# Keys of the first four blocks taken tile by tile, and the last result pieces cut 384 and 128 wide, in a one-layer attention and linear-attention kernel

## The chip, the cores and the metric

The kernel runs on the 8 cores of one Trainium2 chip. Each core computes 256 of the 2048 tokens; nothing is exchanged between cores. The metric is the device time in microseconds of the slowest core.

## The reference

One layer on x (2048 x 1024, float32) with a condition vector c:

- mod = silu(c) @ ada_w + ada_b gives shift, scale and gate, 1024 numbers each; h = rms_norm(x) * norm_g * (1 + scale) + shift.
- h @ w_in gives the columns of two branches. Branch A is attention over a window of two chunks of 64 tokens, with a sink per head. Branch B is gated linear attention: the state of a chunk is the decayed sum over all earlier tokens of key times value, and the decay comes from 16 low-rank columns.
- out = (sigmoid gates * branches, each projected to 1024) @ w_out; x + gate * out; a last rms_norm times final_norm_g.

So a core needs, for its 256 tokens, the keys (256 columns) and low-rank columns (16) of all 2048 tokens up to its own: 272 columns for 16 blocks of 128 tokens.

## The kernel before, in words

Each engine has its own program, written out by hand; they meet at semaphores. Weights and activations are split into a high and a low part of a rounded float32 format (declared F32R), and a product is three matmuls (`three`, line 546): high by high, high by low, low by high. Some products take plain float32 operands instead.

**The start (up to about 65 us).** SyncE (line 452 on) issues nearly all loads on one queue, in program order: tables, the rows of block 0, the key weights `wkz_raw` in two halves, the eight 512 KB tiles of the scale part of ada_w (tiles 0 and 1 are one load on ScalarE's queue), rows of blocks 1 to 3, eight tiles of the shift part with rows of blocks 4 and 5 among them, small constants, and then columns and rows of later blocks, some of which wait for semaphores.

VectorE multiplies each scale tile with silu(c) and sums (`dot_c`, line 1029; `scale_of`, line 1033), which gives `gscale`, one column per tile. ScalarE scales the key weights with it (`scaled_key_weights`, line 1552, plain float32; `key_weights_high`, line 1597, F32R high part; VectorE makes the low part, `key_weights_low`, line 1045). TensorE turns the rows of blocks 0 to 5 (`block_turn`, line 558), ScalarE copies them out (`block_copy`, line 1546), and TensorE multiplies them with the scaled weights (`keys_plain`, line 569): 8 tiles k per block, each one plain float32 product of 272 columns, which the trace shows as two records. Tile k waits for `wkz_scaled_ready` k + 1. Between them stand `identity_products`, which compute nothing that is read.

The shift part enters as one row: `shift_of` (line 1052) gives shift, `key_shift` (line 609) multiplies it with the key weights, and VectorE copies the row (`kz_row`, line 1210). `keys_read` (line 1146) then takes the keys of a block out of PSUM with the token's norm factor (`rms_first`, line 1097, for the first four blocks before; `seed_first` and `square` on ScalarE feed it) and adds `kz_row`. The low-rank columns go through `za_transpose`, `low_rank_high`, `low_rank`, `decay_logits`, `log_terms`, `log_decay`, `decay_sums`, `weights` and `weighted_keys`, and then `outer(0)` (line 663) starts the sum over blocks. Blocks 6 and 7 are multiplied as split products by `keys` (line 581), placed between those steps. Their columns are loaded by `cols` (line 420), whose splits are `cols_high` (line 1559) and `cols_low` (line 1072).

**The middle.** From `outer(0)` on, TensorE runs the blocks' keys and outer products (`scan_step`), then the projections of the core's own tokens, branches, gates and merge, with the weights streamed in quarters.

**The end.** The output projection is made in the pieces of the list `PIECES` (line 64): half i of the tokens, first column, width. For each piece TensorE runs 24 products (8 tiles by three, `own_fill` "out", line 899; `by_token`, line 722: 128x128 weights from the activations, `width` moving columns from w_out), VectorE multiplies by the gate row and adds x (`residual`, line 1411), ScalarE sums squares (`piece_squares`, line 1857), and GpSimd multiplies by final_norm_g (line 539). `final_norm` (line 1437), `final_seed` and `second_half` (lines 1864 and 1872) scale and store a half. VectorE's order at the end is `residual(3)`, `final_norm(0)`, `mean_begins(3)`, `residual(4)`, `final_norm(1)`.

## Time and profile before

| what | value |
|---|---|
| time before, median of 3 runs | 333.71 us (333.4, 333.71, 352.8) |
| profiled execution, its own time | 333.35 us |
| its span, slowest core (core 5) | 331.6 us |
| spans of the eight cores | 329.7 to 331.6 us |
| mean granted TensorE clock of the cores | 0.990 (core 2) to 0.998 |
| TensorE, VectorE, ScalarE, GpSimd busy | 94%, 65%, 52%, 6% |
| moved by DMA | 59.30 MB, mean 179 GB/s |

The profile is of core 5 unless another is named. Times in it are us from the start of the span. An entry in square brackets at the end of a timeline row is the idle time of the engine just ahead of it and what ended it. PEld is TensorE's weight load. Matmul ends are modelled, so the pace of matmuls is read from their starts: a row with "xN" covers N records from its start to its last end.

### The profile page before, as it was taken

How to read it: one execution, taken by the hardware profiler on the slowest of the kernel's cores; microseconds unless marked ns; L12 is line 12 of the kernel's file. 1: busy time of each engine (PE TensorE's matmuls, PEld its weight loads, DVE VectorE, ACT ScalarE, POOL GpSimd, SP SyncE). 2: the span in 40 equal slices, each digit the busy share in tenths (PEclk: the TensorE clock that was granted, in tenths of full speed). 3: DMA queues.
4: the chain of work that ended last, by engine and by line, in shares of the span. 5: the costliest groups of instructions: out<-in, count | busy, mean ns of one | idle time of the engine just before them, and what ended most of it. 6: DMA issues, size and time to landing. Idle time of an engine off the chain costs nothing.

```text
span 331.6 us, 4690 instructions; the slowest of 8 cores (329.7 to 331.6 us)
## 1 busy us (share of the span) xinstructions
PE 310.8 (94%) x1756; PEld 246.5 (74%) x1756; DVE 215.0 (65%) x445; ACT 172.6 (52%) x324; POOL 19.3 (6%) x17
## 2 busy tenths in 40 slices
PE   3988989899999999999999999999999999999992
PEld 3966857755767666667998878887778888888792
DVE  2453887838597987965278495828476525677734
ACT  2456628768356563826252866416436447353423
POOL 0000000000000000000000112000000000243131
PEclk9999999999999999999999999999999999999999
DMA  6999994967956696000436260085364457967003
GB/s 155 306 322 317 327 325 155 254 252 223 306 162 232 164 327 208 0 2 0 112 143 211 90 209 2 0 253 160 123 229 151 168 190 229 242 226 245 10 0 127
DMA packets 16618, 59.30 MB, mean 179 GB/s; under 512 B 1954, under 2 KB 2132, under 8 KB 16468
## 3 DMA queue, kind: packets, MB, share of 16 engines
q1 hardware_dynamic: 16036, 57.44, 54.6%
q10 hardware_dynamic: 560, 1.57, 1.7%
q8 instruction: 14, 0.23, 0.3%
q14 instruction: 8, 0.07, 0.1%
HBM read 57.95 MB, written 1.05 MB: 178 GB/s over the span
## 4 chain that ended last, share of the span: by engine, by line
PE 58%; DMA 12%; DVE 11%; SPq 8%; ACT 7%; issue 3%; DVEq 0%; ACTq 0%
PE bank L548 15%; PE bank L550 14%; PE bank L549 14%; PE bank L677 6%; DMA xr_raw<-in_x_rows 6%; SPq L417 4%; DMA xt_raw<-in_x_cols 4%; DVE w_lo L1203 2%; DMA w_raw<-in_w_panels 2%; DVE gate_tiles L1031 1%; SPq L434 1%; PE bank L785 1%; SPq L466 1%; PE bank L659 1%; ACT xt_hi L1563 1%
## 5 line engine op out<-in xcount | busy, mean ns | idle before, releaser
L1203 DVE TENSOR_TENSOR w_lo<-w_raw,w_hi 128x1024 fp32r<-128x1024 f32 x52 | 63.8, 1256 | 29.4 <-ACT w_hi L1595 29.2
L1595 ACT ACTIVATE w_hi<-w_raw 128x1024 fp32r<-128x1024 f32 x52 | 52.6, 1053 | 8.0 <-DMA w_raw<-in_w_panels 8.0
L548 PE MATMUL bank<-w_hi,h_hi 128*128 128x512 f32 x112 | 44.9, 401 | 0.0
L550 PE MATMUL bank<-w_hi,h_lo 128*128 128x512 f32 x112 | 43.8, 391 | 0.0
L549 PE MATMUL bank<-w_lo,h_hi 128*128 128x512 f32 x112 | 43.7, 390 | 0.0
L677 PE MATMUL bank<-xr_raw,kd 128*128 128x512 f32 x64 | 28.8, 592 | 0.0
L548 PEld LDWEIGHTS bank<-w_hi,h_hi 128*128 128x128 f32 x112 | 21.0, 188 | 4.7 <-issue 0.7
L550 PEld LDWEIGHTS bank<-w_hi,h_lo 128*128 128x128 f32 x112 | 21.0, 188 | 4.6
L549 PEld LDWEIGHTS bank<-w_lo,h_hi 128*128 128x128 f32 x112 | 21.1, 188 | 4.0
L677 PEld LDWEIGHTS bank<-xr_raw,kd 128*128 128x128 f32 x64 | 11.6, 190 | 11.6 <-issue 11.5
L548 PE MATMUL bank<-h_hi,w_hi 128*128 128x256 f32 (+1 forms) x64 | 19.2, 300 | 0.0
L550 PE MATMUL bank<-h_hi,w_lo 128*128 128x256 f32 (+1 forms) x64 | 18.5, 289 | 0.0
L549 PE MATMUL bank<-h_lo,w_hi 128*128 128x256 f32 (+1 forms) x64 | 18.5, 289 | 0.0
L1031 DVE SCALAR_TENSOR_TENSOR ada_scale<-ada_scale,c_silu 128x1024 f32<-128x1024 f32 x8 | 9.7, 1223 | 11.8 <-DMA ada_scale<-in_ada_t 7.2
L519 POOL TENSOR_TENSOR gt_lo<-gt_plain,gt_hi 128x512 fp32r<-128x512 f32 x4 | 5.1, 1280 | 201.7 <-ACT gt_hi L1736 201.7
L548 PE MATMUL bank<-wkz_hi,xt_hi 128*128 128x272 f32 x56 | 16.6, 297 | 0.1
L550 PE MATMUL bank<-wkz_hi,xt_lo 128*128 128x272 f32 x56 | 16.2, 289 | 0.0
L549 PE MATMUL bank<-wkz_lo,xt_hi 128*128 128x272 f32 x56 | 16.1, 288 | 0.0
L548 PE MATMUL bank<-w_hi,m_hi 128*128 128x512 f32 (+1 forms) x40 | 14.2, 355 | 0.2 <-DVE m_lo L1408 0.2
L677 PE MATMUL bank<-xr_raw,kd_odd 128*128 128x512 f32 x32 | 14.4, 592 | 0.0
L550 PE MATMUL bank<-w_hi,m_lo 128*128 128x512 f32 (+1 forms) x40 | 13.9, 348 | 0.0
L549 PE MATMUL bank<-w_lo,m_hi 128*128 128x512 f32 (+1 forms) x40 | 13.9, 347 | 0.0
(259 smaller groups left out, 687.8 us busy)
## 6 DMA issues: line engine op xcount, KB each, us to landing
w_raw<-in_w_panels SPq DMA_DIRECT2D x52, 512.0 KB, 6.4
xr_raw<-in_x_rows SPq DMA_DIRECT2D x12, 512.0 KB, 10.6
gate_tiles<-in_ada_t SPq DMA_DIRECT2D x8, 512.0 KB, 8.9
xt_raw<-in_x_cols SPq DMA_DIRECT2D x7, 512.0 KB, 8.8
ada_scale<-in_ada_t SPq DMA_DIRECT2D x6, 512.0 KB, 16.7
ada_shift<-in_ada_t SPq DMA_DIRECT2D x6, 512.0 KB, 14.7
xt_raw_more<-in_x_cols SPq DMA_DIRECT2D x3, 512.0 KB, 13.0
h_raw<-in_x_own SPq DMA_DIRECT2D x1, 1280.0 KB, 8.9
```

Source lines behind the costliest of these rows:

```text
L417: sp.dma_start(dst[:, k:k + n, :], ada_t[8 * group + k:8 * group + k + n].rearrange("j p d -> p j d")).then_inc(loaded[i], 16)
L434: sp.dma_start(rows_of(s), x_rows[s]).then_inc(rows_landed(s)[0], 16)
L466: sp.dma_start(w_al_raw[at:at + n, :], w_alpha[0:n, :]).then_inc(consts_loaded, 16)
L519: T(gt_lo[:, 2 * t:2 * t + 2], gt_plain[:, 2 * t:2 * t + 2], gt_hi[:, 2 * t:2 * t + 2].bitcast(F32), ALU.subtract).then_inc(gt_ready, 1)
L548: mm(o, a_hi, b_hi, start=start, stop=False)
L549: mm(o, a_hi, b_lo, start=False, stop=False)
L550: return mm(o, a_lo, b_hi, start=False, stop=stop)
L659: mm(c_acc[:], later_r[:], part, start=p == 0 and part is hi, stop=False, skip_group_check=True)
L677: last = mm(o, kd_of(p)[:, i, a], rows_of(s)[:, b], start=s == 0, stop=s == PREFIX - 1)
L1031: V.scalar_tensor_tensor(tile, tile, 0.5, c_silu[:], ALU.mult, ALU.mult, accum_out=mod[:, at:at + 1]).then_inc(done, 1)
L1203: V.tensor_tensor(w_lo[:, r], w_raw[:, r], w_hi[:, r].bitcast(F32), ALU.subtract).then_inc(w_ready, 1)
L1595: A(w_hi[:, q % RING], w_raw[:, q % RING], ACT.Copy).then_inc(w_hi_ready, 1)
```

## The change

Four things are different.

1. SyncE's order: rows of block 1 before scale tiles 2 and 3; rows of blocks 2 to 5 among the scale tiles and ahead of all shift tiles; the shift tiles last.
2. TensorE's order: each weight tile is multiplied with all blocks that are turned, as it comes; the identity products after `block_turn(0)` are cut from 20 to 6; all of blocks 0 to 5 and the whole `key_shift` stand ahead of the wait for the constants; `keys(6)` and `keys(7)` are cut up anew around the steps of the decay.
3. VectorE and ScalarE follow: all `key_weights_low` ahead of all `shift_of`; `rms_first` takes the six early blocks at once, after the last `shift_of`; `masks` moves into `log_decay(0)`; the high part of a key-weight tile is made right after its scaled form; squares of blocks 1 to 5 come later.
4. The last two pieces of the output are 384 and 128 columns wide instead of 256 and 256.

```diff
-PIECES = ((0, 0, 512), (1, 0, 512), (0, 512, 512), (1, 512, 256), (1, 768, 256))
+PIECES = ((0, 0, 512), (1, 0, 512), (0, 512, 512), (1, 512, 384), (1, 896, 128))
...
-RMS_FIRST = 4
-RMS_ORDER = [2, 3, OWN, *range(4, OWN)]
+RMS_FIRST = 6
+RMS_ORDER = [3, OWN, *range(4, OWN)]
...
             rows(0)
             sp.dma_start(wkz_raw[:, :4, :], wkz_in[:, :4, :]).then_inc(wkz_loaded[0], 16)
+            rows(1)
             ada(ada_scale, 1, scale_loaded, 1)
             ada(ada_scale, 1, scale_loaded, 2)
-            rows(1)
             sp.dma_start(wkz_raw[:, 4:, :], wkz_in[:, 4:, :]).then_inc(wkz_loaded[1], 16)
-            for i in range(3, len(ADA_TILES)):
-                ada(ada_scale, 1, scale_loaded, i)
             rows(2)
+            ada(ada_scale, 1, scale_loaded, 3)
+            ada(ada_scale, 1, scale_loaded, 4)
             rows(3)
+            ada(ada_scale, 1, scale_loaded, 5)
+            ada(ada_scale, 1, scale_loaded, 6)
+            rows(4)
+            rows(5)
             ada(ada_shift, 0, shift_loaded, 0)
...
-            ada(ada_shift, 0, shift_loaded, 1)
-            rows(4)
-            for i in range(2, len(ADA_TILES)):
+            for i in range(1, len(ADA_TILES)):
                 ada(ada_shift, 0, shift_loaded, i)
-            rows(5)
             cols(6)
...
             keys_plain(0, (0, 1))
-            identity_products(8)
             block_turn(1)
-            identity_products(6)
-            keys_plain(0, (2, 3))
-            keys_plain(1, range(4))
-            keys_plain(0, (4, 5))
-            keys_plain(1, (4, 5))
-            block_turn(2)
-            for k in (6, 7):
+            keys_plain(1, (0, 1))
+            for k in (2, 3):
                 keys_plain(0, (k,))
                 keys_plain(1, (k,))
+            block_turn(2)
+            keys_plain(2, range(4))
+            for s in range(3):
+                keys_plain(s, (4,))
+            for s in range(3):
+                keys_plain(s, (5,))
             block_turn(3)
-            keys_plain(2, range(KB))
-            keys_plain(3, range(KB))
-            key_shift((0, 1, 2))
+            keys_plain(3, range(6))
+            for s in range(4):
+                keys_plain(s, (6,))
             block_turn(4)
-            keys_plain(4, range(KB))
-            key_shift((3, 4, 5))
+            for s in range(4):
+                keys_plain(s, (7,))
+            keys_plain(4, range(4))
+            block_turn(5)
+            keys_plain(4, range(4, KB))
+            keys_plain(5, range(KB))
+            key_shift(range(6))
             key_shift((6, 7))
-            block_turn(5)
-            keys_plain(5, range(2))
             pe.wait_ge(consts_loaded, 16 * CONSTS)
             za_transpose(0)
-            keys_plain(5, range(2, 5))
+            keys(6, range(1))
             decay_logits(0)
-            keys_plain(5, range(5, KB))
+            keys(6, range(1, 6))
             za_transpose(1)
-            keys(6, range(4))
+            keys(6, range(6, KB))
+            keys(7, range(4))
             decay_logits(1)
-            keys(6, range(4, KB))
             pe.wait_ge(masks_ready, 1)
-            keys(7, range(2))
+            keys(7, range(4, 7))
             decay_sums(0)
             za_transpose(2)
-            keys(7, range(2, KB))
+            keys(7, range(7, KB))
             outer(0)
...
-            shift_of(0)
-            shift_of(1)
             for i in range(len(ADA_TILES)):
                 key_weights_low(i)
+            for i in range(len(ADA_TILES)):
+                shift_of(i)
             dve.wait_ge(consts_loaded, 16 * CONSTS)
-            shift_of(2)
             rms_first()
-            for i in range(3, len(ADA_TILES)):
-                shift_of(i)
...
             low_rank_weights_low()
+            cols_low(6)
+            low_rank(0)
             keys_read(2)
             keys_read(3)
-            low_rank(0)
-            cols_low(6)
-            masks()
-            low_rank(1)
-            log_decay(0, lambda: rms_pair(2))
             cols_low(7)
+            log_decay(0, lambda: (low_rank(1), masks()))
             keys_read(4)
             keys_read(5)
...
             block_copy(0)
             scaled_key_weights(0)
+            key_weights_high(0)
             block_copy(1)
-            scaled_key_weights(1)
-            scaled_key_weights(2)
+            for i in (1, 2):
+                scaled_key_weights(i)
+                key_weights_high(i)
             square(0)
+            block_copy(2)
+            for i in (3, 4):
+                scaled_key_weights(i)
+                key_weights_high(i)
+            block_copy(3)
+            for i in (5, 6):
+                scaled_key_weights(i)
+                key_weights_high(i)
+            block_copy(4)
             square(1)
...
-            square(4)
-            square(5)
-            block_copy(5)
-            seed_pair(2)
+            block_copy(5)
+            for s in range(2, EARLY):
+                square(s)
+            seed_first()
+            low_rank_weights()
+            cols_high(6)
             low_rank_high(0)
-            cols_high(6)
+            cols_high(7)
             log_terms(0)
             low_rank_high(1)
-            cols_high(7)
             log_decay_high(0)
```

## Rows read from the trace of the kernel before

**Rows 1.** The page: busy time and share of the span, by engine

```profile
PE 310.8 (94%) x1756; PEld 246.5 (74%) x1756; DVE 215.0 (65%) x445; ACT 172.6 (52%) x324; POOL 19.3 (6%) x17
```

**Rows 2.** Windows, core 5: engines' busy time, clock, DMA share, GB/s

```profile
20.00:30.00 10.00, 8.37 (x45) 6.38 (x44) 5.68 (x12) 6.78 (x15) 0.00 (x0) 1.00 1.00 318
...
150.00:200.00 50.00, 50.00 (x350) 43.51 (x349) 33.43 (x72) 27.38 (x59) 2.55 (x2) 1.00 0.40 127
```

**Rows 3.** Timeline of TensorE, core 5, the start

```profile
28.24 1.09 PE L566 MATMUL bank<-tables,xr_raw 128*128 128x128 f32 x8 [1.03 <-DMA xr_raw<-in_x_rows]
...
31.89 3.83 PE L576 MATMUL bank<-wkz_scaled,xt_raw 128*128 128x272 f32 x16
...
61.22 0.36 PE L548 MATMUL bank<-wkz_hi,xt_hi_more 128*128 128x272 f32 x1 [1.48 <-DVE xt_lo_more L1074]
...
65.22 3.60 PE L677 MATMUL bank<-xr_raw,kd 128*128 128x512 f32 x8
```

**Rows 4.** Timeline of ScalarE, core 5: last rows' landing, then a log step

```profile
49.35 1.06 ACT L1570 ACTIVATE squares_early<-xr_raw 128x1024 f32<-128x1024 f32 x1 [5.85 <-DMA xr_raw<-in_x_rows]
...
60.20 0.63 ACT L1625 ACTIVATE lscr<-lscr 128x512 f32<-128x512 f32 x1
```

**Rows 5.** Timeline of ScalarE, core 7: the same landing

```profile
47.96 1.06 ACT L1570 ACTIVATE squares_early<-xr_raw 128x1024 f32<-128x1024 f32 x1 [4.06 <-DMA xr_raw<-in_x_rows]
```

**Rows 6.** Timeline of VectorE, core 5, the start

```profile
42.44 0.17 DVE L1065 TENSOR_SCALAR small<-small 128x4 f32<-128x4 f32 x1
...
47.74 1.22 DVE L1031 SCALAR_TENSOR_TENSOR ada_shift<-ada_shift,c_silu 128x1024 f32<-128x1024 f32 x1
...
49.98 0.44 DVE L1210 COPY kz_row<-bank 128x272 f32<-128x272 f32 x1 [0.82 <-PE bank L613]
50.45 0.91 DVE L1148 SCALAR_TENSOR_TENSOR kz<-bank,small,kz_row 128x272 f32<-128x272 f32 x2
...
54.93 1.23 DVE L1074 TENSOR_TENSOR xt_lo<-xt_raw,xt_hi 128x1024 fp32r<-128x1024 f32 x1 [1.12 <-ACT xt_hi L1563]
...
63.57 0.88 DVE L1174 SCALAR_TENSOR_TENSOR kd<-kz,small,weight 128x256 f32<-128x256 f32 x2 [1.08 <-ACT weight L1638]
```

**Rows 7.** Timeline of TensorE, core 2

```profile
25.66 2.26 PE L576 MATMUL bank<-wkz_scaled,xt_raw 128*128 128x272 f32 x6 [2.07 <-ACT wkz_scaled L1557]
```

**Rows 8.** Windows of core 2 (the clock is the third number from the end)

```profile
27.00:28.00 1.00, 1.00 (x5) 0.58 (x4) 0.78 (x3) 0.09 (x2) 0.00 (x0) 0.50 1.01 324
...
30.00:31.00 1.00, 1.00 (x6) 0.84 (x5) 0.00 (x0) 1.00 (x4) 0.00 (x0) 1.00 0.92 278
```

**Rows 9.** Timeline of TensorE, core 5: other shapes, then the last three pieces

```profile
8.62 3.77 PE L607 MATMUL bank<-tables 128*128 128x128 f32 x30
...
169.89 0.95 PE L738 MATMUL bank<-tables,la_own 128*128 128x2 f32 x8
...
311.37 0.39 PE L549 MATMUL bank<-w_lo,m_hi 128*128 128x512 f32 x1
...
319.33 0.28 PE L548 MATMUL bank<-w_hi,m_hi 128*128 128x256 f32 x1
...
324.96 0.28 PE L550 MATMUL bank<-w_hi,m_lo 128*128 128x256 f32 x1
```

**Rows 10.** Timeline of VectorE, core 5, the end

```profile
322.47 0.42 DVE L1419 TENSOR_TENSOR tmp<-bank,gate_row 128x256 f32<-128x256 f32 x1 [1.46 <-PE bank L550]
...
323.58 0.61 DVE L1444 SCALAR_TENSOR_TENSOR small<-small 128x1 f32<-128x1 f32 x1
...
324.89 0.15 DVE L1434 SCALAR_TENSOR_TENSOR small<-small 128x1 f32<-128x1 f32 x1
325.35 0.42 DVE L1419 TENSOR_TENSOR tmp<-bank,gate_row 128x256 f32<-128x256 f32 x1 [0.30 <-PE bank L550]
325.81 0.43 DVE L1421 TENSOR_TENSOR res<-res,tmp 128x256 f32<-128x256 f32 x1
```

**Rows 11.** Timeline of GpSimd, core 5, the end

```profile
323.43 0.74 POOL L539 TENSOR_TENSOR gate_a<-res,final_row 128x256 f32<-128x256 f32 x1 [1.05 <-DVE res L1421]
```

More of the change, by code:

```diff
@@ L1644, in _ @@
             scaled_key_weights(0)
+            key_weights_high(0)
             block_copy(1)
-            scaled_key_weights(1)
-            scaled_key_weights(2)
+            for i in (1, 2):
+                scaled_key_weights(i)
+                key_weights_high(i)
             square(0)
-            square(1)
-            for i in range(3, len(ADA_TILES)):
-                scaled_key_weights(i)
-            block_copy(2)
-            key_weights_high(0)
-            key_weights_high(1)
-            block_copy(3)
-            for i in range(2, len(ADA_TILES)):
-                key_weights_high(i)
-            square(2)
-            square(3)
+            block_copy(2)
[7 more added lines that the diff above has]
+            block_copy(4)
+            square(1)
+            block_copy(5)
+            for s in range(2, EARLY):
+                square(s)
             seed_first()
             low_rank_weights()
-            block_copy(4)
-            square(4)
-            square(5)
-            block_copy(5)
-            seed_pair(2)
+            cols_high(6)
             low_rank_high(0)
-            cols_high(6)
+            cols_high(7)
             log_terms(0)
             low_rank_high(1)
-            cols_high(7)
             log_decay_high(0)
```

## The prediction

> **What bounds the kernel now.** I read the page first, then a table of windows, then the timelines of TensorE, VectorE and ScalarE up to 66 us and from 311 us on. The page shows TensorE busy for 94% of the span [rows 1]; what it idles lies almost wholly ahead of 62 us and after 325 us. In 150 to 200 us it is busy for all of the 50 us at full clock, with DMA at 0.40 [rows 2]. At the start it is the other way round: in 20 to 30 us the DMA share is 1.00 at 318 GB/s and TensorE is busy for 8.4 of 10 us [rows 2]. So from `outer(0)` at 65.22 us [rows 3] to the last piece the kernel runs at TensorE's pace, and a start that reaches `outer(0)` x us earlier should end x us earlier. An edit before it counts by how it moves that one point; an edit of the last pieces counts in full.
>
> At the start, the last load of the early group (rows of block 5) lands at 49.35 us on core 5 and 47.96 on core 7 [rows 4, 5]. The last shift product begins at 47.74 and the key row is copied at 49.98 [rows 6]. After that TensorE idles 1.48 us for the low part of block 7's columns [rows 3].
>
> **The order of the loads.** No byte is added, and the queue is full, so each position keeps its landing time: 524 KB at 318 GB/s are 1.65 us a position [rows 2]. The last position belongs now to the last shift tile instead of the rows of block 5. It lands at 49.35 on core 5 and about 48 on core 7 [rows 4, 5]. Blocks 0 to 5 stop waiting for rows; what is late next is the shift. SyncE's later loads (columns of 6 to 8, then rows of 6, 7 and the own blocks) queue behind the same bytes. Rows of block 6 wait for the last shift sum and are issued about 2 us later, the own rows (which wait for block 5's keys) about 4 us earlier; neither is read for 10 us more, so I put both at nothing.
>
> **Is TensorE ready by then?** A key tile is 0.229 x 2 = 0.46 us (16 records from 31.89, [rows 3]), a turn of a block about 0.94 (the 1.09 of the row at 28.24 less the overlap of its last record, [rows 3]). The last scale tile takes the position after block 2's old one, which landed at 28.24 [rows 3], so about 29.9. VectorE's sum (1.35) and ScalarE's scaling (0.5) make the eighth weight tile at 31.7. Still to do then, counted from the new order: about 34 tiles and 2 turns, 17.5 us, so 49.2. That is level with the landing, and TensorE is not the later one. Tile-by-tile work has moved into a time in which TensorE had slack.
>
> **The key row.** From the start of the last shift product to the shift value are 1.42 us (1.22 and its small sums). On core 5: 49.35 + 1.42 = 50.77. The row's product and its wait took 0.82 [rows 6], but now `rms_first` stands between on VectorE: six dependent small instructions, about 0.2 us each as from 42.44 on [rows 6], 1.24 together. The row is copied at 52.0, 2.0 us later than 49.98. On core 7 the same sum is 47.96 + 1.42 + 1.24 = 50.6, only 0.4 later than there now.
>
> **From the key row to `outer(0)`.** Now this takes 65.22 - 49.98 = 15.24 us, because block 5's tiles and both split blocks lie in it. In the new order the chain is: row and two reads 1.38 [rows 6]; the low-rank weights 0.45 and `cols_low(6)` 1.2 [rows 6]; then on TensorE 12 of the 16 tiles of blocks 6 and 7 at 3 x 0.126 = 0.38, one product of logits and a transpose, 5.1; the second logits 0.3; ScalarE's three log steps at 0.63 [rows 4], 1.85; `log_decay` 0.65; `weighted_keys` 0.88 [rows 6]; semaphores 0.3. Sum 12.1. Gain here 3.1, loss before it 2.0 on core 5 and 0.4 on core 7. `outer(0)` comes 1.1 us earlier on core 5 and 2.7 on core 7. The slowest core decides; I take the middle, -1.9. The bounds are -3.1 (a core whose last tile lands at 46 us) and -1.1.
>
> **The clock.** In the new order TensorE has almost nothing between the last shift product and the first tile of block 6: on core 7 from about 49.8 to 53.6 with 0.2 us of work, on core 5 longer. Core 2 shows what may follow. There TensorE idled 2.07 us before 25.66, and from 27 us its granted clock was 0.50, the 1.2 GHz level, although it was busy; by 30 us it was 1.00 again [rows 7, 8]. That is about 3 us at half pace. No row shows a gap as long as the new one that keeps the full clock after it. If such a stretch falls on blocks 6 and 7, 3 us at half pace lose up to 1.5 us of the chain. Bounds: 0 and 1.6. As the new gap is longer than the one that cost core 2 its clock, and there are eight cores, I take +1.2. In the sparse stretch from 16 to 30 us the same could happen with fewer identity products as cover; it would cost up to 1.5 there, of which 0.4 is hidden by `rms_first`. I keep that for the range.
>
> Start together: -1.9 + 1.2 = -0.7 us (from -3.1 to +1.0).
>
> **The last pieces.** Both pieces stay 24 products. At 512 columns the pace is (319.33 - 311.37) / 35 = 0.227 us, at 256 it is (324.96 - 319.33) / 47 = 0.120 [rows 9]. At 384, between them, it is 0.173: 4.16 us, so the narrow piece starts at 323.49.
>
> No row has an F32R product narrower than 256. Lower bound: what a weight load alone paces. Eight records with two moving columns lie 0.10 us apart [rows 9], so 2.4 us. Upper bound: a product of 128 columns with plain float32 operands, two records 0.117 apart, 0.234 us [rows 9], so 5.6 us. The two rows are far apart. The upper one has the very shape (128x128 weights, 128 columns, both operands stored as float32) and the lower one another, so I take the upper, knowing it is close to even.
>
> The Trainium skill speaks against me here: TensorE: Matmul & The Clock Gate, section "Back-to-back issue gap", has about 81 ns for a weight-load and matmul pair at 128 columns. By it the piece would be 1.9 us, and the end would be set as in the first rival. No row here shows the pair in this format.
>
> With the upper bound TensorE starts its last product at 329.0 and VectorE starts 0.27 after its end, as now (325.35 against 325.08): 329.4. The gate product and the sum are narrower, 0.285 each (0.42 at 256 [rows 10], 1.23 at 1024 [rows 6], 0.135 per 128 columns). The sum ends at 330.0 instead of 326.24 [rows 10]: +3.7. The last square is narrower by 0.1. The end moves by +3.6.
>
> With the lower bound TensorE is out of it, and VectorE is late: `residual(3)` starts at 323.75 instead of 322.47 and is 0.27 longer. Then `final_norm(0)`, whose 0.61 us instruction ends with GpSimd's multiply (323.58 + 0.61 = 324.19; 323.43 + 0.74 = 324.17, [rows 10, 11]); that multiply is now 384 wide and 1.0 us long. VectorE is free at 326.85 instead of 325.04 [rows 10], `residual(4)` ends at 327.5 instead of 326.24, and with the shorter square the end moves by +1.1. So the end loses either way, between 1.1 and 3.6. The cover that `residual(3)` and `final_norm(0)` had behind a 2.9 us piece is gone.
>
> **Sum.** -0.7 + 3.6 = +2.9 us. The profiled execution took 333.35 us, so 336.3; the median of the three runs is 0.36 above it, which I leave as spread.
>
> **Rivals.**
> - Narrow products at the weight load's pace. For: the pace from 512 to 256 falls with the width. Against: nothing below 256 in this format was seen. Sum -0.7 + 1.1 = +0.4, 333.8 us.
> - The other side, not slower: the key row's chain pays in full. Place: between the key row and `outer(0)`; price -2.7 to -3.1; it needs TensorE to keep its clock through the gap, and decides against the end's 1.1 as soon as the start gains more than that, with the narrow pace as in the first rival. For: on core 7 the last early load lands at 47.96 [rows 5], and core 5 kept its clock through its 1.48 us gap [rows 3] (the tiles after it keep their pace of 0.126). Against: core 2 [rows 7, 8]. Sum -1.9 + 1.1 = -0.8, 332.6 us; at best 331.4.
> - The start does not do what it says: the last shift tile hides the tile-by-tile gain on one core, or half clock falls on both sparse stretches. Start +0.5 to +1.0, with the wide price of the end: +4.3, 337.7 us.
>
> **Chances.** Forecast 0.47, first rival 0.20, second 0.23, third 0.10. The forecast's own range is 335.2 to 337.4. To hold 8 in 10 the range goes from 332.2 (most of the second rival) to 337.6. 2% are 6.7 us, about what a measurement of this kernel can tell from no change; no case reaches that. Faster by more 0.01, within 0.96, slower by more 0.03.
>
> **What would show it.** Right: the key row copied at 50.5 to 52 us with `rms_first` just ahead; `outer(0)` at 62.5 to 65; a stretch near 0.5 clock between 51 and 59 us on some core; the last 24 products about 0.23 us apart; `residual(4)` waiting for TensorE. Wrong: these products 0.10 us apart or less and `residual(4)` following `mean_begins(3)` at once; the clock at 1.00 throughout; rows of block 1 or the last shift tile landing far from their positions; or `outer(0)` early and the gain lost again by 100 us, where TensorE already idles now and then for VectorE.

## The result, and the profile after

| | before | changed kernel |
|---|---|---|
| median, us | 333.71 (15 runs, 333.05 to 360.23) | 335.05 (15 runs, 334.01 to 336.36) |
| ratio to before | | 1.0046, 95% interval 1.0031 to 1.0061 |
| profiled execution, us | 333.35 | 335.05 |
| slowest core, its span | core 5, 331.6 | core 4, 333.2 |
| mean span of the 8 cores | 330.59 | 331.36 |

The change costs 1.3 us, which is small but clear of the noise (the interval is 1.0 to 2.0 us). The forecast was 336.3 us with a range of 332.2 to 337.6. The time lies in that range, which takes in the first rival's 333.8 too, but just below the forecast's own (335.2 to 337.4). It came that near by errors that partly cancel: the term of the tail, 3.6, measured 1.3, and nothing in the sum stood for the distance from the mean of the cores to the slowest one. In every execution of the experiments below, those of the kernel before too, four cores of the chip ran at a lower mean granted clock (0.93 to 0.98, in a few 0.82 to 0.91), so differences are read there on the mean span of the other four, called undisturbed (0.97 to 1.00), without the few executions in which these fell below 0.95 as well.

The page of the changed kernel, busy time by engine [rows 1]:

```profile
PE 310.6 (93%) x1728; PEld 246.3 (74%) x1728; DVE 214.8 (64%) x439; ACT 172.8 (52%) x322; POOL 19.5 (6%) x17
```

TensorE has 28 instructions fewer, and lost only 0.2 us of busy time. So what changed must be read from where its work lies. Piece 3 below is the last but one of the output: pieces are counted from 0, as in `residual(3)`, and the recorded expectations call it the third piece. The profiled executions' slowest cores, step by step (the last two rows from the unrounded spans, 331.55 and 333.25):

| step | before, core 5 | after, core 4 | difference |
|---|---|---|---|
| key row copied at | 49.98 | 50.42 | +0.44 |
| from there to `outer(0)` | 15.24 | 14.73 | -0.51 |
| from there to the start of piece 3 | 254.11 | 254.52 | +0.41 |
| from there to the end of the last residual sum | 6.90 | 8.21 | +1.31 |
| from there to the end of the span | 5.32 | 5.37 | +0.05 |
| outside the span | 1.80 | 1.80 | 0.00 |

That is the whole 1.70 us between the two executions. The tail carries most of it. The same steps as means over the eight cores are +0.32, -0.97, +0.17, +1.31 and 0.0 (+0.8 in the mean span).

**The start.** Timeline of TensorE, core 4, from the last products of the key row to `outer(0)` [rows 3]. The columns are start, duration, engine, line, operation, output and inputs, shape, count, and in brackets the idle time ahead with what ended it:

```profile
45.15 3.37 PE L614 MATMUL bank<-wkz_raw,small 128*128 128x272 f32 x14
49.30 0.73 PE L614 MATMUL bank<-wkz_raw,small 128*128 128x272 f32 x2 [0.78 <-DVE small L1062]
51.90 0.38 PE L627 MATMUL bank<-tables,kz 128*16 128x128 f32 x2 [1.88 <-DVE kz L1149]
53.61 0.57 PE L549 MATMUL bank<-wkz_hi,xt_hi 128*128 128x272 f32 x1 [1.32 <-issue]
53.97 0.43 PE L550 MATMUL bank<-wkz_lo,xt_hi 128*128 128x272 f32 x1
54.20 0.43 PE L551 MATMUL bank<-wkz_hi,xt_lo 128*128 128x272 f32 x1
...
65.15 1.53 PE L678 MATMUL bank<-xr_raw,kd 128*128 128x512 f32 x3 [1.17 <-DVE kd L1175]
```

Between 50.03 and 53.61 TensorE does 0.38 us of work. The first products of block 6 then come 0.23 us apart and last 0.43, where products of this shape are 0.126 apart at full clock. The windows of the same core say why (the third number from the end is the granted clock):

```profile
50.00:52.00 2.00, 0.12 (x2) 0.12 (x2) 1.85 (x6) 0.16 (x1) 0.00 (x0) 1.00 0.27 74
52.00:54.00 2.00, 0.68 (x4) 0.42 (x3) 1.91 (x4) 1.62 (x3) 0.00 (x0) 0.59 0.98 328
54.00:56.00 2.00, 2.00 (x11) 2.00 (x11) 2.00 (x3) 1.10 (x3) 0.00 (x0) 0.50 0.96 242
...
58.00:60.00 2.00, 2.00 (x13) 1.83 (x13) 0.65 (x3) 1.03 (x3) 0.00 (x0) 0.71 1.06 326
60.00:62.00 2.00, 2.00 (x18) 2.00 (x17) 1.95 (x8) 0.79 (x2) 0.00 (x0) 1.00 1.23 283
```

From about 52.4 us, with the window after 52 at 0.59, to about 59.2, with the one after 58 at 0.71, TensorE runs at the 1.2 GHz level. All eight cores show such a stretch somewhere between 50.6 and 59.3 us. It lasts some 3.4 us on cores 0, 2, 3 and 6 and some 6.8 us on the other four. None shows one in 16 to 30 us, where core 2 had one of 3.4 us in the kernel before [rows 8].

VectorE, core 4, the last shift product and the key row [rows 6]:

```profile
47.82 1.22 DVE L1035 SCALAR_TENSOR_TENSOR ada_shift<-ada_shift,c_silu 128x1024 f32<-128x1024 f32 x1 [1.21 <-DMA ada_shift<-in_ada_t]
...
50.42 0.44 DVE L1211 COPY kz_row<-bank 128x272 f32<-128x272 f32 x1
50.89 0.91 DVE L1149 SCALAR_TENSOR_TENSOR kz<-bank,small,kz_row 128x272 f32<-128x272 f32 x2
```

The copy has no idle time ahead: `rms_first` fills the time in which TensorE makes the row. On core 4 VectorE waits 1.21 us for the last shift tile, until 47.8.

**The tail.** TensorE, core 4 [rows 9], the last two pieces, then VectorE [rows 10] and GpSimd [rows 11] beside them:

```profile
319.67 0.33 PE L549 MATMUL bank<-w_hi,m_hi 128*128 128x384 f32 x1
...
323.85 0.22 PE L549 MATMUL bank<-w_hi,m_hi 128*128 128x128 f32 x1
323.91 0.27 PE L550 MATMUL bank<-w_lo,m_hi 128*128 128x128 f32 x1
...
326.37 0.28 PE L551 MATMUL bank<-w_hi,m_lo 128*128 128x128 f32 x1
```

```profile
324.12 0.56 DVE L1418 TENSOR_TENSOR tmp<-bank,gate_row 128x384 f32<-128x384 f32 x1 [2.76 <-PE bank L551]
...
325.50 0.87 DVE L1443 SCALAR_TENSOR_TENSOR small<-small 128x1 f32<-128x1 f32 x1
...
327.08 0.16 DVE L1433 SCALAR_TENSOR_TENSOR small<-small 128x1 f32<-128x1 f32 x1
327.27 0.29 DVE L1418 TENSOR_TENSOR tmp<-bank,gate_row 128x128 f32<-128x128 f32 x1
327.59 0.29 DVE L1420 TENSOR_TENSOR res<-res,tmp 128x128 f32<-128x128 f32 x1
```

```profile
325.35 1.01 POOL L540 TENSOR_TENSOR gate_a<-res,final_row 128x384 f32<-128x384 f32 x1 [2.62 <-DVE res L1420]
```

The 384-wide products are (323.85 - 319.67) / 24 = 0.174 us apart, the 128-wide ones (326.37 - 323.91) / 22 = 0.112. From the first product of the 384-wide piece to the last of the 128-wide one are 6.70 us; it was 5.63 with two pieces of 256. Still TensorE is not what the last residual waits for: the row at 327.27 has no bracket, it follows `mean_begins(3)` at once. The 0.87 us instruction on a single column ends at 326.37, and GpSimd's multiply at 325.35 + 1.01 = 326.36. The same instruction takes 0.22 us in the last block's norm (329.00 on this core), where GpSimd has nothing left to do.

### The profile page after: what moved, and what is told of

It reads as the page before. It is cut to its first block, busy times and chain, and to the rows that moved or that the text cites. A ratio compares the mean times of both kernels' runs of the same rounds, so it can differ in the third digit from the quotient of the medians.

```text
span 333.2 us, 4633 instructions; the slowest of 8 cores (330.5 to 333.2 us)
## 1 busy us (share of the span) xinstructions
PE 310.6 (93%) x1728; PEld 246.3 (74%) x1728; DVE 214.8 (64%) x439; ACT 172.8 (52%) x322; POOL 19.5 (6%) x17
## 4 chain that ended last, share of the span: by engine, by line
PE 61%; DVE 12%; DMA 9%; SPq 9%; ACT 5%; issue 3%; DVEq 0%; ACTq 0%
PE bank L549 16%; PE bank L551 15%; PE bank L550 15%; PE bank L678 6%; DMA ada_shift<-in_ada_t 5%; DMA xt_raw<-in_x_cols 4%; SPq L417 4%; SPq L434 2%; SPq L470 2%; DVE w_lo L1204 1%; DVE gate_tiles L1035 1%; PE bank L786 1%; PE bank L660 1%; ACT squares L1569 1%; ACT xt_hi L1562 1%
## 5 line engine op out<-in xcount | busy, mean ns | idle before, releaser
L549 PE MATMUL bank<-wkz_hi,xt_hi 128*128 128x272 f32 x56 | 17.8, 318 | 1.3 <-issue 1.3
L550 PE MATMUL bank<-wkz_lo,xt_hi 128*128 128x272 f32 x56 | 17.1, 305 | 0.0
L551 PE MATMUL bank<-wkz_hi,xt_lo 128*128 128x272 f32 x56 | 17.1, 304 | 0.0
L577 PE MATMUL bank<-wkz_scaled,xt_raw 128*128 128x272 f32 x48 | 12.7, 404 | 2.6 <-ACT xt_raw L1549 1.5
L549 PE MATMUL bank<-w_hi,m_hi 128*128 128x512 f32 (+2 forms) x40 | 14.4, 359 | 0.0
L551 PE MATMUL bank<-w_hi,m_lo 128*128 128x512 f32 (+2 forms) x40 | 14.3, 357 | 0.0
```

What stands on the lines that cost most here:

```text
L549: mm(o, a_hi, b_hi, start=start, stop=False)
L550: mm(o, a_hi, b_lo, start=False, stop=False)
L551: return mm(o, a_lo, b_hi, start=False, stop=stop)
L577: last = mm(key_bank(s)[:, :KZ], xt_early[s][:, k * P:(k + 1) * P], wkz_scaled[:, k, :], start=k == 0, stop=k == KB - 1)
```

## The experiments

My theory after reading the two traces had three parts: the tail costs +1.3 us, of which TensorE's uneven split is one part and VectorE's string of small work the other; the start gains in the mean; and the half clock at 51 to 60 us eats two thirds of what the start could gain. The rivals: the cost sits in the start; TensorE's half clock lies beside VectorE's and ScalarE's chain and costs nothing; the clock falls for what TensorE did earlier, not for the gap.

The first eight kernels ran on one chip, the last four on another; each batch, of which the first chip had two, has executions of the kernel before in it. "Span" is the mean over the four undisturbed cores, less that of the kernel before in the same batch, with a 95% interval resampled over the executions (7 to 11 each). "Row to outer" is the time from the copy of the key row to `outer(0)` in the profiled execution, on the same four cores. "Last sum" counts from the start of piece 3 to the end of the last residual sum.

| kernel | span, us | row to outer | last sum |
|---|---|---|---|
| before (the profile of the rows, all eight cores) | | 15.22 to 15.24 | 6.90 |
| tail alone | +1.16 (0.60 to 1.80) | 15.23 to 15.24 | 8.21 |
| start alone | -1.42 (-1.99 to -0.93) | 12.36 to 15.07 | 6.90 |
| start alone, again | -1.43 (-1.95 to -0.90) | 13.86 to 14.34 | 6.90 |
| changed, gaps filled | -1.00 (-1.48 to -0.52) | 12.35 to 12.36 | 8.21 |
| start, gaps filled | -2.42 (-2.95 to -1.91) | 12.35 to 12.36 | 6.90 |
| start, gaps filled, again | -2.72 (-3.17 to -2.30) | 12.35 to 12.36 | 6.90 |
| the same, roots earlier | -2.31 (-2.90 to -1.70) | 12.35 to 12.36 | 6.90 |
| changed, tail in another order | -0.18 (-0.83 to 0.44) | 14.74 to 15.08 | 7.81 |
| changed kernel | +0.78 (0.28 to 1.23) | 13.55 to 13.87 | 8.21 |
| start, first gap filled | -1.93 (-2.36 to -1.53) | 12.35 to 12.36 | 6.90 |
| start, early products back | +0.15 (-0.33 to 0.61) | 13.71 to 14.80 | 6.90 |
| 320 and 192 | +0.29 (-0.17 to 0.69) | 15.22 to 15.23 | 7.41 |

### One half of the change at a time

Tail alone, the edit on the kernel before:

```diff
-PIECES = (..., (1, 512, 256), (1, 768, 256))
+PIECES = (..., (1, 512, 384), (1, 896, 128))
```

> The kernel before with the last two pieces 384 and 128 columns wide, start untouched. Theory (from the trace after): the 128-wide products come every 0.112 us, so TensorE's last two pieces take 6.7 us against 5.6, and the last residual waits for VectorE behind final_norm(0); from the third piece's start to the end of the last sum 6.90 us becomes 8.2, and the kernel is 1.2 to 1.3 us slower than before (about 335.0). Recorded prediction's pace of 0.234: +3.6 us (337.3). Rival that the change's cost lies in the start and not in the tail: no difference from before.

The last sum ends 8.21 us after the start of piece 3 on every undisturbed core, +1.31, and the span is 1.16 longer. The recorded term of +3.6 is excluded, and so is the rival that the cost lies in the start.

Start alone: the changed kernel with the same line put back. It ran in both batches of the first chip.

> The changed kernel with the last two pieces 256 and 256 columns wide as before. Theory: outer(0) starts 0.7 us earlier in the mean of the cores, but 0.0 to 0.3 later on the slowest one; the time is -0.7 to +0.3 us from before (333.0 to 334.0), and the granted clock is still at half level for about 4 us somewhere in 51 to 60 us. Rival that the new order at the start carries the cost: +1.2 us or more (335 or over).

> The start of the change alone (last two pieces 256 and 256 wide), on another chip than the first time, where one die's clock was lowered late in the kernel. Theory: outer(0) 0.7 us earlier in the mean of the cores than in the kernel before, 12.4 us after the key row plus 1 to 2.4 us of half clock; the time -0.7 to +0.3 us from before. Rival that the new start carries the change's cost: +1.2 us or more.

The start is no cost: it gives 1.4 us both times, more than I expected (-0.7 to +0.3). The half clock stays on seven of the eight undisturbed cores; one keeps 1.00. Timelines of TensorE, start alone, core 0 and then core 1 of one execution:

```profile
49.96 0.38 PE L627 MATMUL bank<-tables,kz 128*16 128x128 f32 x2 [1.59 <-DVE kz L1149]
51.66 0.56 PE L549 MATMUL bank<-wkz_hi,xt_hi 128*128 128x272 f32 x1 [1.33 <-issue]
52.03 0.43 PE L550 MATMUL bank<-wkz_lo,xt_hi 128*128 128x272 f32 x1
```

```profile
50.72 0.38 PE L627 MATMUL bank<-tables,kz 128*16 128x128 f32 x2 [1.59 <-DVE kz L1149]
52.42 0.36 PE L549 MATMUL bank<-wkz_hi,xt_hi 128*128 128x272 f32 x1 [1.33 <-issue]
52.62 0.28 PE L550 MATMUL bank<-wkz_lo,xt_hi 128*128 128x272 f32 x1
```

The gaps are the same, 1.59 and 1.33 us, and the one core goes on at half pace (a product lasts 0.43) and the other at full (0.28). Core 1 reaches `outer(0)` 12.36 us after its key row.

The first sparse stretch, which the prediction kept for its range, is not free either. On core 2 of the same execution the clock also falls, from 22.0 to 25.4 us. The window, and the key row of that core:

```profile
22.00:24.00 2.00, 2.00 (x8) 1.55 (x8) 0.86 (x1) 0.83 (x2) 0.00 (x0) 0.50 1.04 369
```

```profile
51.64 0.44 DVE L1211 COPY kz_row<-bank 128x272 f32<-128x272 f32 x1 [1.95 <-PE bank L614]
```

VectorE waits 1.95 us for the row, because TensorE came late to it; it had waited 1.61 us for a weight tile just before the clock fell. And the key row is the latest of the four (the others: 48.47 to 49.23). Of the undisturbed cores with the new start 3 of 48 have such a stretch at 20 to 26 us, each with the latest key row of its four (51.64, 51.00 and 51.90). With the old start 3 of 16 have one, at 26.5 to 30 us. Half pace over 3.4 us is, by an estimate, 1.7 us of TensorE's work; how much of the delay is due to it and how much to late weight tiles is not shown.

### Filling the gaps

Seven products of the identity between the last key-row product and the za transposition, four behind it, into a bank that holds nothing at that time:

```diff
             key_shift((6, 7))
+            warm(7)
             pe.wait_ge(consts_loaded, 16 * CONSTS)
             za_transpose(0)
+            warm(4)
             keys(6, range(1))
```

where `warm(n)` issues n times `mm(c_acc[:, :P], ident, ident, start=True, stop=True)`. Once on the changed kernel, twice with the last pieces 256 and 256 wide:

> The changed kernel with 7 extra identity products of 128 columns after the last key-row product and 4 after the first za transposition, into a bank that holds nothing then. Theory (the clock falls because TensorE is nearly idle from 50 to 53.6 us): granted clock 1.00 in every 2 us window from 50 to 62 us on all cores, split products 0.126 apart there and not 0.226, outer(0) 1.2 to 1.5 us earlier than in the changed kernel, the time 1.0 to 1.5 us below it. Rival (VectorE and ScalarE's chain of the decays sets outer(0), TensorE's half clock lies beside it): the clock is 1.00 but outer(0) moves by less than 0.4. Rival (the clock falls for another reason): the clock still shows 0.50.

> The same extra products, with the last two pieces 256 and 256 wide. Theory: both gains add, outer(0) 1.9 us before that of the kernel before and the tail as before: 331.5 to 332.3 us, faster than both kernels. Rival (the chain of the decays hides the clock): 333.0 to 333.7, as the start alone.

> The start of the change with 7 and 4 extra identity products in the gaps around the first za transposition, last two pieces 256 and 256 wide, on another chip than the first time. Theory: granted clock 1.00 from 50 to 62 us, outer(0) 12.36 us after the key row on every core, 1.3 to 1.9 us before that of the start alone, and all of it is still there at the end: 331.3 to 332.3 us. Rival (given back later: with outer(0) earlier, a stage behind it waits for a transfer): from outer(0) to the third result piece over 0.7 us more than in the kernel before (253.4), time over 332.8.

On every undisturbed core the time from the key row to `outer(0)` becomes 12.35 or 12.36 us, against a mean of 14.26 in the changed kernel's profile. The clock does cost time on the path; the rival that VectorE and ScalarE hide it is out. With the old tail the spans are 2.4 and 2.7 us below the kernel before. Between filled gaps with the new tail and with the old one lie 1.42 us, the tail once more. What is gained can reach the end whole: in the second profile core 0 has 253.20 us from `outer(0)` to piece 3, and the kernel before had 252.99 to 254.11. It isn't always so. Core 1 of the same execution has 254.90, of which TensorE waits 1.53 at 94 us for `la_lo` of VectorE, the wait seen below on the changed kernel. Cores 2 and 3 have 255.13 and 255.14: their granted clock is 0.81 in three stretches of 4 to 5 us (72.5 to 76.7, 164.0 to 169.0 and 286.3 to 291.1 on core 2). Such stretches don't come with the filled gaps: tail alone, with the old start, has them on its cores 2 and 3 too, and 254.73 and 254.66 us there.

Only the first gap filled, `warm(7)` without `warm(4)`:

> The start of the change with only the 7 extra identity products between the last key-row product and the first za transposition (none behind it), last two pieces 256 and 256 wide. Theory (the two gaps together let the clock fall, with the whole sparse stretch over 5 us; closing one leaves too short a stretch): granted clock 1.00 from 50 to 62 us on every core, outer(0) 12.4 us after the key row, the time as with both groups of extra products. Rival (either gap is enough): half clock stays on some cores and outer(0) comes 13.5 us or more after the key row.

TensorE, core 4:

```profile
49.74 1.88 PE L613 MATMUL bank<-tables 128*128 128x128 f32 x14
51.51 0.38 PE L632 MATMUL bank<-tables,kz 128*16 128x128 f32 x2
53.21 0.36 PE L549 MATMUL bank<-wkz_hi,xt_hi 128*128 128x272 f32 x1 [1.33 <-issue]
...
62.37 1.95 PE L683 MATMUL bank<-xr_raw,kd 128*128 128x512 f32 x4 [1.13 <-DVE kd L1182]
```

The second gap is still there with its 1.33 us, and all eight cores have 12.35 to 12.36 us from the key row on. On the undisturbed cores the window from 50 to 52 us shows 0.92 to 0.99 and not 1.00 as I expected, the later ones 1.00. That is the end of a stretch at 0.81 which begins at about 44 us, ahead of the gap; the changed kernel and the next one, in the same batch, have one there too, and fall to 0.50 after it all the same. Seven products are enough. The second gap filled alone was not run.

The 14 identity products that the change removes, put back on the start alone:

```diff
             keys_plain(0, (0, 1))
+            identity_products(8)
             block_turn(1)
+            identity_products(6)
             keys_plain(1, (0, 1))
```

> The start of the change with the 14 removed identity products put back around the turn of block 1, last two pieces 256 and 256 wide. Theory (they have nothing to do with the half clock at 51 to 60 us, which follows from the gap at 50 to 53.6): the half clock there stays on most cores, outer(0) 13.6 to 14.9 us after the key row; the time within 0.3 us of the start alone. Rival (the fall hangs on what TensorE did early): clock 1.00, outer(0) at 12.4.

The half clock stays, and none of the eight cores reaches 12.36. The fall at 51 to 60 us does not hang on these products. The start alone was not in this batch, so the +0.15 of the span prices nothing by itself.

### Other edits at the start and the end

The roots ahead of the last shift product, on the kernel with filled gaps and old tail:

```diff
-            for i in range(len(ADA_TILES)):
+            for i in range(len(ADA_TILES) - 1):
                 shift_of(i)
-            dve.wait_ge(consts_loaded, 16 * CONSTS)
             rms_first()
+            shift_of(len(ADA_TILES) - 1)
+            dve.wait_ge(consts_loaded, 16 * CONSTS)
```

> The kernel with the extra products and the old tail, with the blocks' roots (rms_first, 1.2 us on VectorE) taken ahead of the last shift product, where VectorE waits about 1.2 us for the last shift tile. Theory (the roots stand between the last shift product and the key row, beside TensorE's last two key-row products of 0.73 us): key row 0.3 to 0.5 us earlier after the last shift tile's landing, the time 0.3 to 0.5 us below the same kernel without this. Rival (last tile lands before the roots are through, and VectorE is later with the product): no gain or +0.3.

TensorE, core 1:

```profile
44.33 3.37 PE L619 MATMUL bank<-wkz_raw,small 128*128 128x272 f32 x14
48.07 0.73 PE L619 MATMUL bank<-wkz_raw,small 128*128 128x272 f32 x2 [0.37 <-DVE small L1069]
```

No gain; the span is 0.4 us above its twin, within the noise of both. On all four undisturbed cores VectorE now starts the last shift product straight behind the roots, with no wait for the tile, and then waits 0.89 us for TensorE's row. So the roots only push the product back: on core 1 TensorE comes to the key row's products at 44.33 and has to wait 0.37 us for the last of them. In the twin, with the roots behind, TensorE runs these 16 records without a wait on three of the four cores. My reading from core 4 of the changed kernel (1.21 us of waiting for the tile) was not the usual core.

The changed kernel with the left half of the first row block scaled only after the last residual (`scale_left(0)` split off `final_norm(0)`), and the first store issued after the last seed on ScalarE:

```diff
             final_norm(0)
             mean_begins(3)
             residual(4)
+            scale_left(0)
             final_norm(1)
+            scale_left(1)
```

> The changed kernel (pieces 384 and 128 wide) with the scaling of the first row block's left half put behind the last residual on VectorE, and the first row block's store put behind the last piece's square and seed on ScalarE. Theory (VectorE comes to the last residual 0.5 us after TensorE has let go of the last piece): from the third piece's start to the end of the last sum 8.21 us becomes 7.75, and the end 0.4 to 0.5 us earlier than in the changed kernel; +0.8 remains against 256 and 256, which is TensorE's own 1.07 less the 0.26 that the shorter last residual saves. Rival (TensorE's narrow products alone set the last sum): 8.21 stays.

VectorE, core 1:

```profile
322.60 0.87 DVE L1443 SCALAR_TENSOR_TENSOR small<-small 128x1 f32<-128x1 f32 x1
...
323.78 0.15 DVE L1433 SCALAR_TENSOR_TENSOR small<-small 128x1 f32<-128x1 f32 x1
323.96 0.29 DVE L1418 TENSOR_TENSOR tmp<-bank,gate_row 128x128 f32<-128x128 f32 x1
324.29 0.29 DVE L1420 TENSOR_TENSOR res<-res,tmp 128x128 f32<-128x128 f32 x1
324.61 0.78 DVE L1451 TENSOR_SCALAR gate_a<-gate_a,small 128x512 f32<-128x512 f32 x1
```

8.21 becomes 7.81 on the undisturbed cores: without the 0.49 us scaling VectorE comes to the last residual 0.40 earlier. It starts 7.20 us after the start of piece 3 (316.76 on this core). With two pieces of 256 it started 0.39 after TensorE's last product began, which puts TensorE's release at 6.70 + 0.39 = 7.09 here, so it is still 0.1 late. The tail's +1.31 is then TensorE's 6.70 - 5.63 = 1.07, and 0.51 for which VectorE is late, less 0.27 for the narrower last residual (0.29 and 0.29 in place of 0.42 and 0.43). The order of VectorE's work explains 0.40, as the theory has it; 0.91 stay.

The changed kernel itself, in the last batch:

> The changed kernel itself, on the chip of the earlier runs, so that the parts stand beside the whole. If the parts add: tail alone (+0.95 on cores 0 to 3) and start alone (-1.34) give -0.4 against the kernel before on cores 0 to 3. Rival (the parts act on each other, as the first result's +1.34 on another chip would have it): +1 or more there.

It was another chip after all. There the whole is +0.78 us (0.28 to 1.23) on four cores. Tail and start alone, on the first chip, add to -0.26. So neither expectation came out, -0.4 for adding parts or +1 and more for parts that act on each other. With the tail at 1.31 the start is worth -0.5 on this chip and -1.4 on the other, each with some 0.5 of noise to either side. The first result agrees with the smaller one (-0.66 in `outer(0)`). One profile of each chip has the old start: its `outer(0)` comes at 64.91 in the mean of the four cores on the first chip (tail alone) and at 64.13 on the second (320 and 192), so part of the difference could lie in the start that is compared with. Which of the two is usual, and whether the chip is the reason, the runs leave open.

Pieces of 320 and 192 columns on the kernel before:

```diff
-PIECES = (..., (1, 512, 256), (1, 768, 256))
+PIECES = (..., (1, 512, 320), (1, 832, 192))
```

> The kernel before with the last two pieces 320 and 192 columns wide. Theory (a split product costs its width above some 256 columns, and 0.11 us however narrow below it): products of 192 columns 0.11 apart and of 320 columns 0.147 apart, so TensorE takes 6.1 us for the two pieces where 256 and 256 take 5.63, and from the third piece's start to the end of the last sum 6.90 us becomes 7.3 to 7.5. Rival (the pace follows the width): 192 columns 0.09 apart, TensorE 5.6 us, last sum at 6.9 to 7.0.

TensorE, core 4, and then VectorE:

```profile
318.41 0.30 PE L548 MATMUL bank<-w_hi,m_hi 128*128 128x320 f32 x1
...
321.93 0.25 PE L548 MATMUL bank<-w_hi,m_hi 128*128 128x192 f32 x1
322.01 0.28 PE L549 MATMUL bank<-w_lo,m_hi 128*128 128x192 f32 x1
...
324.48 0.28 PE L550 MATMUL bank<-w_hi,m_lo 128*128 128x192 f32 x1
```

```profile
325.07 0.36 DVE L1419 TENSOR_TENSOR tmp<-bank,gate_row 128x192 f32<-128x192 f32 x1
```

320 columns: (321.93 - 318.41) / 24 = 0.147. 192 columns: (324.48 - 322.01) / 22 = 0.112, the same as 128. The last sum comes after 7.41 us. The rival (0.09 apart) is out. At either width the narrow piece costs 24 times 0.112, and what the wide one takes on comes on top of that. Of the splits of this half that were run, 256 and 256 ends earliest by the last sum; the span of 320 and 192 (+0.29, -0.17 to 0.69) does not tell the two apart.

## Why the prediction was right and where it was wrong

**The failed step: the pace of the narrow products.** The text took 0.234 us, the price of a plain float32 product of 128 columns, "knowing it is close to even", against a lower bound of 0.10. Measured is 0.112, near the lower bound. By the forecast's own second branch the tail then costs +1.1; it measured +1.31 to the last sum, and all of that is still there at the end of the span. The sign that it was to be told by came out on the other side: `residual(4)` follows `mean_begins(3)` at once. The mechanism of the first rival, down to the one-column instruction that ends with GpSimd's multiply, is what the trace shows. The row with the same shape had another operand format: a plain float32 product is two records, a split one is a single record, and one record of that row was 0.117 by the same reading. The measured pace stood in [rows 9], in both rows that served as bounds. From record to record, the eight with two moving columns start 0.112 apart from the second on (169.917 to 170.587, six steps), not 0.10; only the first two lie closer. The thirty with 128 columns start 0.112 apart from the fifth on; the first steps, of up to 0.21, begin before the granted clock rises at 9.15 us, and they raise the mean. So a record took 0.112 at 2 and at 128 columns alike, and with one record per split product the lower bound, read as 0.112, was the price.

The Trainium skill, TensorE: Matmul & The Clock Gate, "Back-to-back issue gap", gave about 81 ns for such a pair. The trace has 112 ns in this format, so the measurement decides against both figures; the page was nearer than the 234 that I took, and its branch was the right one.

**The landing of the last shift tile.** The forecast kept positions and landing times and put the key row at 52.0 on core 5 and 50.6 on core 7. Measured are 49.05 and 50.81. On core 5 the last shift tile was there by 46.5 and not by 49.35: the landing on one core in one execution is no property of the core. In the mean of the eight the row came 0.32 later than before. `rms_first` stands ahead of the copy as foretold, and it hides TensorE's row instead of adding its 1.24 in full.

**From the key row to `outer(0)`.** The chain was put at 12.1 us; with the clock held it measures 12.36. This step held, to 0.3 us.

**The clock.** The fall was foretold for 51 to 59 us, and it came, on all eight cores. Its price was put at 1.2 us with a bound of 1.6. It measured 14.26 - 12.36 = 1.90 in the mean, beyond the bound. On the four cores where the stretch lasts some 3.4 us, as in rows 8, the price is 1.3 to 1.5, within the bound; on the four where it lasts some 6.8 us it is 2.2 to 2.5. The duration was what the forecast had too small. In this execution the clock did not fall on the first sparse stretch; later profiles show that it can there.

**The sum of the start** was -0.7 and measured -0.66 in the mean of the cores. That is a row 0.3 late instead of 1.2, a chain shorter by 2.9 instead of 3.1, and a clock of 1.9 instead of 1.2. The first and the last error cancel, so the number is luck.

**The whole.** With the right pace my sum is the first rival's 333.8 us, and that is 1.25 below what was measured. Of this, 0.2 are the tail, 0.2 the stretch from `outer(0)` to piece 3, and 0.9 is the step from the mean of the cores to the slowest. In the profiled execution before, the slowest core is 1.0 us above the mean; after it is 1.9, and 2.1 in the mean of fifteen executions. The sum had no such step. Part of it can come from the half clock: the time from the key row to `outer(0)` was 15.22 to 15.24 on every core and is 13.67 to 14.87 now, and the slowest core, 4, has one of the longest with a late key row. That this explains all of it isn't shown; the kernel before has only one trace in which all eight cores can be compared. The other part can be read on core 4 itself, in the timelines of ScalarE and then of TensorE:

```profile
88.90 1.06 ACT L1562 ACTIVATE xt_hi<-xt_raw 128x1024 fp32r<-128x1024 f32 x1 [1.97 <-DMA xt_raw<-in_x_cols]
```

```profile
97.40 0.49 PE L653 MATMUL bank<-earlier,all_r 33*128 33x512 f32 x1 [1.19 <-DVE la_lo L1167]
```

The columns of block 10 land at 88.9, VectorE's `cols_low(10)` waits for ScalarE's half of them, all of its later work of that pair is late, and TensorE waits 1.19 us. The prediction named this place as one where an early `outer(0)` could be lost again. It happens on few cores: a wait over 0.3 us between 80 and 102 us is on 1 of 24 cores in the three profiles with the old start (0.49), on 3 of 48 in the six with the new one (0.49, 1.19, 1.43) and on 2 of 40 in the five with filled gaps (1.17, 1.53).

So the time came near the forecast's 336.3 partly by luck, and that the range held says little for the forecast's own branch, as the range takes in the first rival's time too.

The other side's rival (the start in full, -2.7 to -3.1) did not happen because of the clock. With one gap filled it does: `outer(0)` at 61.94 us in the mean of the eight cores, 2.9 before the 64.88 of the kernel before, in one profile each. Filled gaps with the old tail are the version that beats both kernels, with 1.9 to 2.7 us less than the kernel before on the undisturbed cores. Their whole runs have medians of 340.19 against 343.12, 339.15 against 341.70 and, with one gap filled, 340.99 against 344.23 us; all of these are times of cores that are not undisturbed ones, and what the version gains where all eight are is not measured.

## What to carry over

Price a product by its records first (two for plain float32 operands, one for a split product) and by its width second, and expect a floor: with 128x128 weights a record took 0.112 us at 2, 128 and 192 columns, so an uneven split costs TensorE extra time once one part is too narrow to gain from it. Read a pace from record to record, since a merged row hides its first steps. When an edit moves work forward, look at what it leaves behind on TensorE: here 3.6 almost idle microseconds cost 1.9 of the 2.9 us that the new order was worth, and seven identity products, issued into a free bank, gave them back. Sum steps on the mean of the cores, and add the distance to the slowest as a term of its own.

## What I had not expected of the hardware

- The same two gaps, 1.59 and 1.33 us, cost one core the clock and the other not, in the same execution. Of the profiled executions with the new start and open gaps, 27 of 28 undisturbed cores lost it (12.36 us from the key row to `outer(0)` on the one, 13.55 or more on the others). With the first gap filled, or both, none of 20 did. The gaps' length is not all that decides, and what else does stays open.
- The stretch at the 1.2 GHz level lasted some 3.4 us on four cores and some 6.8 us on the other four of the same execution.
- Split products below 256 columns are 0.112 us apart at 128 and at 192; at 256 the pace is 0.120 [rows 9], at 320 0.147, at 384 0.174. Between 128 and 192 the width no longer counts.
- An identity product is two records, 0.112 us each once the row is under way, and 7 products held TensorE for 1.7 to 1.9 us.
- The 512-wide scaling of VectorE took 0.49 us in the changed kernel, but 0.78 when it stood beside GpSimd's 128-wide multiply (the row at 324.61 above).
